# Queries of five B heads in buffers of their own, placed in the A units; three output-weight splits placed earlier

## The chip, the cores and the metric

The kernel runs on the 8 cores of one Trainium2 chip. Its time is the device time in microseconds of the slowest core. PE is the matrix engine (TensorE), DVE the vector engine, ACT the scalar engine, POOL is GpSimd, and SP is the queue that issues most DMAs.

## The reference, cut to what matters

One step of a hybrid decoder layer in fp32: RMSNorm, one input projection, three kinds of mixers, an output projection, RMSNorm and a residual, then an MLP. The part that matters here are two groups of attention heads:

```
A: 6 heads x 64, three strided patterns (128,1) (512,4) (2048,16), merged by softmax denominators
B: 6 query heads, 2 kv heads x 64, window 128, with a learned sink per head
s = einsum(q, k) * SCALE + bias(table, distance);  o = softmax(s) @ v
mix = concat([o_a, o_b, o_c]);   h = mix @ w_out          # 1024 x 1024
```

Beside the 2048 prompt tokens, each of 8 samples has 8 new tokens that attend to cached keys and values.

## The kernel before

Each core computes 256 prompt tokens and 8 sample tokens. Matrix products are exact to fp32 by parts: every operand is split into a high part (ACT rounds it, `w_hi`, `q_hi`) and a low part (DVE subtracts the high part from the source, `w_lo`, `q_lo`), and PE multiplies hi by hi, lo by hi and hi by lo.

The program has stages: input products (to about 184 us), attention, output product (`out`, eight weight tiles), `up`, `down`. Weights come in tiles of 128x1024 (512 KB). SP loads each into one of 4 places of `raw`; ACT and DVE split it into one of 3 places of a ring (`w_hi`, `w_lo`), and PE uses it. The helper is `split_ring(FIRST_OUT + j)` for out tile j.

Attention is a list `ATT` of 25 units: units 0 to 7 are A heads 0 to 3, two halves each (t = 0 and 1); unit 8 is the decode unit (the sample's tokens against the cache); units 9 to 12 are A heads 4 and 5; units 13 to 24 are the six B heads, two halves each. Heads are numbered through: 0 to 5 are A, 6 to 11 are B. Every engine walks the units in a loop, and works on different units in one pass n:

- PE: scores of unit n (L1024, and L1035 for A), turn (transposes by the identity) of unit n-2 (L1059, L1065), weighing with the values of unit n-3 (L1087, L1095). `pick_rows` (L1103) stands in pass 21.
- ACT: exponential of unit n-1 (L1361), `copy_near` of unit n-2 (L1371, the turned probabilities from PSUM to `pt_near`), then the placing of queries, then a split.
- DVE: `copy_far` and reciprocal for unit n-2, sink (L1703) and bias addition with a running least value (L1706, L1712) for unit n, placing, `take_out` of unit n-3 (L1755, into `mix`), split.
- POOL: `mask_bias(head)` (L765 to L771) readies the bias of a head from the rows that SP loads.

A turn waits for the copy of the unit before it, since both use one PSUM bank. Engines run their instructions in the order of the program.

Before PE can score a head, its queries are placed: ACT copies the head's 64 rows of `q` to both halves of the partitions of `q_hi` (two instructions, L1322), DVE computes `q_lo` (two, L1618); for A heads ACT then spreads them (L1331). `q_hi` and `q_lo` have two slots, head % 2, so head h + 2 can be placed only when head h is scored. `heads_placed(n)` says which head is placed in pass n on ACT, and one pass later on DVE:

```python
return [head_of(n) + 2] if ATT[n][0] != "dec" and ATT[n][2] == 1 and head_of(n) + 2 < len(HEADS) else []
```

So heads 7 to 11 are placed in ACT's passes 12, 14, 16, 18 and 20. The weights of out 0 and out 1 are split in ACT's passes NU - 4 = 21 and NU - 2 = 23 and DVE's 22 and 24; out 2 is split at the head of the output stage. SP loads out 0 and out 1 as soon as the decode scores are done (they free `raw`), then the bias rows of heads 5 to 11, each of which waits for a mask, and then out 2 and out 3.

Of the kernel before, what the change touches and what calls it, by code (L numbers as in the profile page):

```python
# [13 lines left out]
P = 128  # L14
# [72 lines left out]
def f32(ap):  # L87
    return ap.bitcast(F32)
# [107 lines left out]
def head_of(n):  # L196
    return HEADS.index((ATT[n][0], ATT[n][1]))
# [44 lines left out]

def heads_placed(n):

    return [head_of(n) + 2] if ATT[n][0] != "dec" and ATT[n][2] == 1 and head_of(n) + 2 < len(HEADS) else []


def build(nc, d):
# [10 lines left out]
    def sb(stack, name, shape, dt=F32):  # L259
        return stack.enter_context(nc.sbuf_tensor(name, shape, dt))  # L260
# [101 lines left out]
    dec_kb = sb(keep, "dec_kb", [P, BWIN])  # L362
    dec_vb = sb(keep, "dec_vb", [P, KVW])
    own_mask = sb(keep, "own_mask", [QROWS, AH, HD])
    keep.close()
    sb(three, "three_place", [P, LATE_PAD // 4])
    m_hi = sb(three, "m_hi", [P, DB, TOK], F32R)
# [57 lines left out]
    dec_compacted = sem("dec_compacted")  # L425
    q_hi_done = sem("q_hi_done")
    q_lo_done = sem("q_lo_done")
    q_spread = sem("q_spread")
    scored = sem("scored")
    biased = sem("biased")  # L430
# [100 lines left out]
    def q_place(head):  # L531

        kind, h = HEADS[head]
        return h // 2 + (0 if kind == "a" else 3), slice((h % 2) * HD, (h % 2 + 1) * HD)

    N_CONST = 6
    N_ATT = 2
    N_FAR_ROWS = 4
# [7 lines left out]
    with ctx, nc.Block() as block:  # L546

        @block.sync
        def _(sp):
# [86 lines left out]
            load_bias(4)  # L636

            sp.wait_ge(scored, parts_before(DEC_AT + 1))
            for j in range(2):
                load(("out", j))  # L640
            for head in range(5, len(HEADS)):
                load_bias(head)
            load(("out", 2))
            load(("out", 3))

            sp.wait_ge(weighed, NU)
            sp.wait_ge(o_taken, NU)
# [168 lines left out]
        def _(pe):  # L816
# [161 lines left out]
            def score(n):  # L978
                kind, h, t = ATT[n]
                p = parts_before(n)  # L980
                if p < ACC:

                    pe.wait_ge(acc_taken, len(FIRST_ENTRIES) - ACC + p + S_PARTS[kind])
                if kind == "dec":
                    pe.wait_ge(dec_in, 16 * N_DEC)
                    pe.wait_ge(dec_placed, AH)

                def bank(i):
                    if p + i >= 4:
                        pe.wait_ge(biased, p + i - 3)  # L990
                    return s_ps[(p + i) % 4]

                if kind == "dec":
                    keys = raw[:].rearrange("p s c -> p (s c)")[:, 0:3 * DEC_KEYS].rearrange("p (b n) -> p b n", b=3)
                    for i, (c0, w) in enumerate(DEC_CHUNKS[0:3]):
                        out = bank(i)[0:QROWS, :]
                        cached = min(w, DEC_KEYS - c0)
                        for b in range(3):
                            last = pe.matmul(out[:, 0:cached], dec_q[:, b, :, :].rearrange("p t h -> p (t h)"), keys[:, b, c0:c0 + cached],  # L999
                                             start=(b == 0), stop=(b == 2))  # L1000
                        if w > cached:
                            for b in range(3):
                                last = pe.matmul(out[:, cached:w], dec_q[:, b, :, :].rearrange("p t h -> p (t h)"), new_kt[:, b, :],
                                                 start=(b == 0), stop=(b == 2))
                        last.then_inc(scored, 1)
                    out, qb = bank(3)[0:QROWS, :], dec_q[:, 3, :, :].rearrange("p t h -> p (t h)")
                    pe.matmul(out[:, 0:BWIN], qb, dec_kb[:], start=True, stop=True)
                    pe.matmul(out[:, BWIN:BWIN + DEC_T], qb, new_kt[:, 3, :], start=True, stop=True).then_inc(scored, 1)
                    return
                head = head_of(n)  # L1010
                s = head % 2
                if t == 0:
                    pe.wait_ge(q_lo_done, 2 * (head + 1))
                    if kind == "a":
                        pe.wait_ge(q_spread, 2 * (head + 1))
                    if head == 0:
                        pe.wait_ge(k_lo_done, 2 * LAST_K)
                parts = [part[:, s, t, :] for part in (q_hi, q_lo)]
                first = 2 * (1 - t)
                keys = (k_near[:, h, :, :] if kind == "a" else kb_hl[:, h // (BH // KVH), :, :])[:, first:first + NEAR // P, :]  # L1020
                keys = keys.rearrange("p b n -> p (b n)")
                out = bank(0)[:, 0:NEAR]
                for x, part in enumerate(parts):
                    last = pe.matmul(out, part[:, 3 * HALF_I:], keys, start=(x == 0), stop=(x == 1))  # L1024
                last.then_inc(scored, 1)
                if kind == "a":

                    out = bank(1)
                    if n == 0:
                        pe.wait_ge(edge_copied, 2)  # L1030
                    width = far_width(t)
                    for c in range(2):
                        far = k_far[:, h, 1 - c, 0:width]
                        for x, part in enumerate(parts):
                            last = pe.matmul(out[:, 0:width], part[:, c * HALF_I:c * HALF_I + P], far, start=(c == 0 and x == 0),  # L1035
                                             stop=(c == 1 and x == 1))
                    last.then_inc(scored, 1)
# [169 lines left out]
        def _(act):  # L1207
# [102 lines left out]
            def place_queries(head):  # L1310

                block_, rows = q_place(head)
                if head == 0:

                    act.wait_ge(acc_done, KEYS_DONE)
                    act.wait_ge(att_zeroed, 3)
                if head >= 2:
                    act.wait_ge(scored, parts_before(last_unit(head - 2) + 1))
                frm = q[rows, block_, 0:OWN].rearrange("p (c t i) -> p t c i", t=2, c=2)
                for x in range(2):  # L1320
                    to = q_hi[x * HD:(x + 1) * HD, head % 2, :, :].rearrange("p t (c i) -> p t c i", i=HALF_I)
                    nc.scalar.copy(to[:, :, 3:, :], frm).then_inc(q_hi_done, 1)  # L1322

            def spread_queries(head):

# [52 lines left out]
            for n in range(NU + 2):  # L1378
                if 0 <= n - 1 < NU:
                    exp(n - 1)  # L1380
                if 0 <= n - 2 < NU:
                    copy_near(n - 2)
                    for head in heads_placed(n - 2):
                        spread_queries(head)
                if n < NU:
                    for head in heads_placed(n):
                        place_queries(head)
                if n in (NU - 4, NU - 2):

                    act.wait_ge(weighed, DEC_AT + 1)  # L1390
                    act.wait_ge(dec_compacted, 2)
                    split_ring(FIRST_OUT + (n - NU + 4) // 2)


            act.wait_ge(weighed, NU)
# [22 lines left out]
                inverse_root([norm_rstd[:, norm, :]], [norm_log[:, norm, :]], [stat[norm % 2][:, 0:TOK]], (norm_log_done, norm + 1), norm_ready)  # L1418

            for j in range(DB):  # L1420
                split_ring(FIRST_OUT + j + 2)
                e = ENTRY["out", j]
                act.wait_ge(acc_done, e + 1)
                take_norm_square(0, j, acc[e % ACC][:, 0:TOK])
# [39 lines left out]
        def _(dve):  # L1464
# [145 lines left out]
            def place_queries(head):  # L1610
                block_, rows = q_place(head)
                frm = q[rows, block_, 0:OWN].rearrange("p (c t i) -> p t c i", t=2, c=2)
                at = slice(rows.start, rows.start + HD)
                dve.wait_ge(q_hi_done, 2 * (head + 1))
                hi = f32(q_hi[at, head % 2, :, :]).rearrange("p t (c i) -> p t c i", i=HALF_I)[:, :, 3:, :]
                for x in range(2):
                    to = q_lo[x * HD:(x + 1) * HD, head % 2, :, :].rearrange("p t (c i) -> p t c i", i=HALF_I)
                    nc.vector.tensor_tensor(to[:, :, 3:, :], frm, hi, ALU.subtract).then_inc(q_lo_done, 1)  # L1618

            split_lo(("xo", 0))  # L1620
            sum_squares(("xo", 0))
# [136 lines left out]
            for n in range(NU + 4):  # L1758
                if 0 <= n - 2 < NU:
                    copy_far(n - 2)  # L1760
                    invert(n - 2)
                if n < NU:
                    add_bias(n)
                if 0 <= n - 1 < NU:
                    for head in heads_placed(n - 1):
                        place_queries(head)
                if 0 <= n - 3 < NU:
                    take_out(n - 3)
                if n in (NU - 3, NU - 1):

                    dve.wait_ge(o_taken, DEC_AT + 1)
                    split_ring(FIRST_OUT + (n - NU + 3) // 2)


            dve.wait_ge(mix_hi, 1)
# [25 lines left out]
                taken(nc.vector.tensor_scalar(to, take(ENTRY[entry])[:, 0:TOK], gains[:, gain, entry[1]:entry[1] + 1], None, ALU.mult))  # L1801

            for j in range(DB):
                split_ring(FIRST_OUT + j + 2)
                gained(0, m[:, j, :], ("out", j), 1)
            split_ring(FIRST_UP + 2)
            dve.wait_ge(x_again, 16)
# [207 lines left out]
```

## Time and profile before

| | us |
|---|---|
| median of 3 runs | 506.32 |
| lowest, highest | 505.32, 506.75 |
| the profiled execution | 506.14 |
| its span on the slowest core (core 0) | 504.3 |
| spans of the other cores | 500.1 to 503.2 |
| PE busy in the span | 489.0 |
| DVE, ACT, POOL busy | 282.5, 231.7, 112.4 |

The span runs from the first to the last instruction of a core; the device time has about 1.8 us around it. Busy times of PE are modelled at their ends, so an idle time in brackets can be shorter than the delay it belongs to. All times in rows are us from the start of the core's own span.

### The profile page before, as it was taken

To read this page: it belongs to the slowest core of one execution; us is meant where nothing else is said; L and a number is where in the kernel's file an instruction comes from. 1 tells how busy PE (TensorE), PEld (TensorE's weight loads), DVE (VectorE), ACT (ScalarE), POOL (GpSimd) and SP (SyncE) were. 2 spreads that over 40 slices of the span, in tenths; PEclk is the share of its full clock that TensorE was granted. 3 is DMA by queue.
4 is the path that set the end of the run, shared out by engine and by line. 5 is a ranking of instruction groups with operands and counts; after the bars stand their busy time and mean duration, and the time that the engine had idled before them with its cause. 6 is when DMAs were issued, how large, how long until landed. Compare 5 with 4: busy or idle time off the path is not lost.

```text
span 504.3 us, 9184 instructions; the slowest of 8 cores (500.1 to 504.3 us)
## 1 busy us (share of the span) xinstructions
PE 489.0 (97%) x3623; PEld 454.8 (90%) x3623; DVE 282.5 (56%) x552; ACT 231.7 (46%) x429; POOL 112.4 (22%) x180
## 2 busy tenths in 40 slices
PE   9999999999999999999999999998999999999992
PEld 9999999877899978685899989998999999999992
DVE  3779622892356567363776577543655544544534
ACT  5557302540144357342685456744756634334321
POOL 0011078112132135212310210422443310000000
PEclk9999999999999999999989999999999999999997
DMA  6787520740032517241314895999756555555602
GB/s 175 216 245 245 150 78 2 148 122 11 13 90 60 188 28 180 71 133 31 63 71 147 247 226 155 264 233 251 273 171 184 200 170 174 199 171 181 197 2 86
DMA packets 28428, 73.73 MB, mean 146 GB/s; under 512 B 11021, under 2 KB 13663, under 8 KB 27696
## 3 DMA queue, kind: packets, MB, share of 16 engines
q1 hardware_dynamic: 26640, 70.99, 48.6%
q0 software_dynamic: 1744, 2.15, 1.9%
q8 instruction: 29, 0.48, 0.4%
q14 instruction: 15, 0.12, 0.1%
HBM read 70.63 MB, written 8.68 MB: 157 GB/s over the span
## 4 chain that ended last, share of the span: by engine, by line
PE 87%; DMA 5%; DVE 3%; ACT 2%; issue 1%; DVEq 0%; POOL 0%; ACTq 0%; POOLq 0%
PE bank L824 23%; PE bank L825 22%; PE bank L826 22%; DMA raw<-in_w 5%; PE bank L947 3%; PE squares L1087 2%; PE squares L1095 2%; PE bank L1024 2%; PE bank L1059 2%; PE squares L1079 1%; PE bank L999 1%; PE bank L1035 1%; ACT w_hi L1242 1%; DVE w_lo L1487 1%; PE bank L1065 1%
## 5 line engine op out<-in xcount | busy, mean ns | idle before, releaser
L1487 DVE TENSOR_TENSOR w_lo<-raw,w_hi 128x1024 fp32r<-128x1024 f32 x85 | 103.9, 1224 | 81.2 <-ACT w_hi L1242 81.1
L1242 ACT CAST w_hi<-raw 128x1024 fp32r<-128x1024 f32 x85 | 88.7, 1046 | 89.9 <-PE bank L826 67.5
L824 PE MATMUL bank<-m_hi,w_hi 128*128 128x264 f32 x320 | 92.1, 288 | 3.3 <-DVE w_lo L1487 2.6
L825 PE MATMUL bank<-m_lo,w_hi 128*128 128x264 f32 x320 | 90.7, 283 | 0.0
L826 PE MATMUL bank<-m_hi,w_lo 128*128 128x264 f32 x320 | 90.6, 283 | 0.0
L824 PE MATMUL bank<-a_hi,w_hi 128*128 128x264 f32 x256 | 72.6, 284 | 0.0
L825 PE MATMUL bank<-a_lo,w_hi 128*128 128x264 f32 x256 | 72.5, 283 | 0.0
L826 PE MATMUL bank<-a_hi,w_lo 128*128 128x264 f32 x256 | 72.5, 283 | 0.0
L824 PEld LDWEIGHTS bank<-m_hi,w_hi 128*128 128x128 f32 x320 | 60.3, 188 | 5.0 <-issue 4.2
L825 PEld LDWEIGHTS bank<-m_lo,w_hi 128*128 128x128 f32 x320 | 60.3, 188 | 0.0
L826 PEld LDWEIGHTS bank<-m_hi,w_lo 128*128 128x128 f32 x320 | 60.0, 188 | 0.0
L811 POOL TENSOR_TENSOR a_lo<-act_sq,a_hi 128x264 fp32r<-128x264 f32 x32 | 32.0, 1001 | 78.8 <-ACT a_hi L1440 78.8
L825 PEld LDWEIGHTS bank<-a_lo,w_hi 128*128 128x128 f32 x256 | 48.2, 188 | 0.0
L824 PEld LDWEIGHTS bank<-a_hi,w_hi 128*128 128x128 f32 x256 | 48.2, 188 | 0.0
L826 PEld LDWEIGHTS bank<-a_hi,w_lo 128*128 128x128 f32 x256 | 48.0, 187 | 0.0
L824 PE MATMUL bank<-near_hi,w_hi 128*128 128x264 f32 (+2 forms) x144 | 42.5, 295 | 0.0
L825 PE MATMUL bank<-near_lo,w_hi 128*128 128x264 f32 (+2 forms) x144 | 42.0, 291 | 0.0
L826 PE MATMUL bank<-near_hi,w_lo 128*128 128x264 f32 (+2 forms) x144 | 41.9, 291 | 0.0
L824 PEld LDWEIGHTS bank<-near_hi,w_hi 128*128 128x128 f32 x144 | 27.3, 189 | 0.2 <-DVE w_lo L1487 0.2
L825 PEld LDWEIGHTS bank<-near_lo,w_hi 128*128 128x128 f32 x144 | 27.3, 189 | 0.1
L826 PEld LDWEIGHTS bank<-near_hi,w_lo 128*128 128x128 f32 x144 | 27.2, 189 | 0.0
L805 POOL TENSOR_TENSOR norm_sum<-norm_sum,square 128x264 f32<-128x264 f32 x12 | 9.1, 761 | 78.6 <-ACT square L1414 78.6
(237 smaller groups left out, 999.4 us busy)
## 6 DMA issues: line engine op xcount, KB each, us to landing
raw<-in_w SPq DMA_DIRECT2D x92, 512.0 KB, 4.2
out_o_a_k_s<-in_cache_a_k SPq DMA_DIRECT2D x8, 382.5 KB, 10.3
out_o_a_v_s<-in_cache_a_v SPq DMA_DIRECT2D x8, 382.5 KB, 13.7
bias_raw<-bias_source SPq DMA_DIRECT2D x24, 96.0 KB, 4.8
raw<-in_dec_k SPq DMA_DIRECT2D x1, 1920.0 KB
dec_v<-in_dec_v SPq DMA_DIRECT2D x1, 1920.0 KB, 10.6
bias_raw<-bias_source SPq DMA_DIRECT2D x12, 104.0 KB, 6.6
x<-in_xq SPq DMA_DIRECT2D x1, 1056.0 KB, 6.4
```

Of the source, the lines that this page charges most:

```text
L805: nc.gpsimd.tensor_tensor(norm_sum[:, norm, :], norm_sum[:, norm, :], frm, ALU.add).then_inc(norm_summed, 1)
L811: nc.gpsimd.tensor_tensor(a_lo[:, f, :], act_sq[:, f % 2, :], f32(a_hi[:, f, :]), ALU.subtract).then_inc(a_lo_done, 1)
L824: pe.matmul(out, w[0], x[0], start=first, stop=False)
L825: pe.matmul(out, w[0], x[1], start=False, stop=False)
L826: return pe.matmul(out, w[1], x[0], start=False, stop=last)
L947: pe.matmul(out[:, 0:P], mean_of[:], mean_of[:], start=True, stop=True)
L1024: last = pe.matmul(out, part[:, 3 * HALF_I:], keys, start=(x == 0), stop=(x == 1))
L1059: last = pe.transpose(tn_ps[:, i * P:(i + 1) * P], prob[:, n % 3, i * P:(i + 1) * P], ident[:])
L1087: last = pe.matmul(out[:, 0:HD], pt_near[:, n % 2, i * P:(i + 1) * P], v_near[:, i + 2 * (1 - t), cols], start=(i == 0), stop=(kind == "b" ...
L1095: last = pe.matmul(out[rows, 0:HD], pt_far[0:keys, n % 2, i * P:(i + 1) * P][:, rows], v_far[0:keys, 1 - c, i, cols], start=False, stop=(i ...
L1242: last = nc.scalar.copy(half(w_hi, unit), raw_of(unit))
L1487: last = nc.vector.tensor_tensor(half(w_lo, unit), raw_of(unit), f32(half(w_hi, unit)), ALU.subtract)
```

## The change

Heads 7 to 11 get buffers of their own, `b_hi` and `b_lo` (one slot each), which hold just the 128 query columns that B needs. With that, placing them waits for no earlier head. They are placed in the first half (t = 0) of A heads 1 to 5: ACT's passes 2, 4, 6, 9 and 11, and DVE's one later. Head 6 and the A heads stay as they were. Out 0, 1 and 2 are split in ACT's passes 13, 15 and 17 (DVE: 14, 16, 18), and the output stage starts without a split. SP loads out 0 to 3 together, ahead of the bias rows of heads 5 to 11. The number and the shapes of all instructions stay.

```diff
 def heads_placed(n):
-    return [head_of(n) + 2] if ATT[n][0] != "dec" and ATT[n][2] == 1 and head_of(n) + 2 < len(HEADS) else []
+    kind, h, t = ATT[n]
+    if kind != "a":
+        return []
+    if t == 1:
+        return [h + 2] if h + 2 <= AH else []
+    return [AH + h] if h else []
+
+FIRST_SPLITS = (13, 15, 17)
...
+    sb(keep, "bias_raw_place", [P, 2287])
+    b_hi = sb(keep, "b_hi", [P, BH - 1, 2, P], F32R)
+    b_lo = sb(keep, "b_lo", [P, BH - 1, 2, P], F32R)
...
             sp.wait_ge(scored, parts_before(DEC_AT + 1))
-            for j in range(2):
+            for j in range(4):
                 load(("out", j))
             for head in range(5, len(HEADS)):
                 load_bias(head)
-            load(("out", 2))
-            load(("out", 3))
...
                 if t == 0:
-                    pe.wait_ge(q_lo_done, 2 * (head + 1))
+                    if head > AH:
+                        pe.wait_ge(b_lo_done, 2 * (head - AH))
+                    else:
+                        pe.wait_ge(q_lo_done, 2 * (head + 1))
...
+                whole = [part[:, head - AH - 1, t, :] for part in (b_hi, b_lo)] if head > AH else [part[:, 3 * HALF_I:] for part in parts]
...
-                if head >= 2:
+                if 2 <= head <= AH:
                     act.wait_ge(scored, parts_before(last_unit(head - 2) + 1))
...
-                if n in (NU - 4, NU - 2):
+                if n in FIRST_SPLITS:
                     act.wait_ge(weighed, DEC_AT + 1)
                     act.wait_ge(dec_compacted, 2)
-                    split_ring(FIRST_OUT + (n - NU + 4) // 2)
+                    split_ring(FIRST_OUT + FIRST_SPLITS.index(n))
...
             for j in range(DB):
-                split_ring(FIRST_OUT + j + 2)
+                if j:
+                    split_ring(FIRST_OUT + j + 2)
...
-                if n in (NU - 3, NU - 1):
+                if n - 1 in FIRST_SPLITS:
                     dve.wait_ge(o_taken, DEC_AT + 1)
-                    split_ring(FIRST_OUT + (n - NU + 3) // 2)
+                    split_ring(FIRST_OUT + FIRST_SPLITS.index(n - 1))
```

ACT from the decode unit's copy on, passes 10 to 14, before (the change's lines are numbered 23 higher there):

```order
L1369 COPY dec_pt<-bank 128x480
L1322 CAST q_hi<-q 64x2x128 x2
L1361 ACTIVATE prob,total<-prob,low 128x736
L1371 COPY pt_near<-bank 128x384
L1361 ACTIVATE prob,total<-prob,low 128x800
L1371 COPY pt_near<-bank 128x384
L1322 CAST q_hi<-q 64x2x128 x2
L1361 ACTIVATE prob,total<-prob,low 128x736
L1371 COPY pt_near<-bank 128x384
L1361 ACTIVATE prob,total<-prob,low 128x385
L1371 COPY pt_near<-bank 128x384
L1322 CAST q_hi<-q 64x2x128 x2
```

The same place in the change:

```order
L1392 COPY dec_pt<-bank 128x480
L1345 CAST q_hi<-q 64x2x128 x2
L1384 ACTIVATE prob,total<-prob,low 128x736
L1394 COPY pt_near<-bank 128x384
L1345 CAST b_hi<-q 64x256 x2
L1384 ACTIVATE prob,total<-prob,low 128x800
L1394 COPY pt_near<-bank 128x384
L1384 ACTIVATE prob,total<-prob,low 128x736
L1394 COPY pt_near<-bank 128x384
L1265 CAST w_hi<-raw 128x1024
L1384 ACTIVATE prob,total<-prob,low 128x385
L1394 COPY pt_near<-bank 128x384
```

The pair for head 11 now stands in pass 11, head 7's has left pass 12, out 0's split stands in pass 13, and pass 14 has no placing.

DVE at passes 3 and 4, before and in the change:

```order
L1712 ISA prob,low<-bank,bias_far,low 128x352
L1712 ISA low 128x1
L1755 TENSOR_SCALAR mix<-squares,inverse 128x64
L1728 COPY pt_far<-bank 32x128
L1729 COPY pt_far<-bank 128x384
```

```order
L1738 ISA prob,low<-bank,bias_far,low 128x352
L1738 ISA low 128x1
L1644 TENSOR_TENSOR b_lo<-q,b_hi 64x256 x2
L1781 TENSOR_SCALAR mix<-squares,inverse 128x64
L1754 COPY pt_far<-bank 32x128
```

The low parts of head 7's queries now stand ahead of the taking of unit 0's output and of `copy_far` of unit 2.

## Rows read from the trace of the kernel before

**Rows 1.** Page, part 1: busy us (share of the span) and instructions of each engine.
```profile
PE 489.0 (97%) x3623; PEld 454.8 (90%) x3623; DVE 282.5 (56%) x552; ACT 231.7 (46%) x429; POOL 112.4 (22%) x180
```

**Rows 2.** Cores view: span and mean granted clock, of the slowest core and of core 5.
```profile
core 0: 504.3 us, clock 0.990
...
core 5: 503.2 us, clock 0.995
```

**Rows 3.** Timeline, PE, core 5: start, us, instruction, count [idle before, releaser].
```profile
249.84 0.42 PE L1024 MATMUL bank<-kb_hl,q_hi 128*128 128x384 f32 x1
...
251.19 0.42 PE L1024 MATMUL bank<-kb_hl,q_hi 128*128 128x384 f32 x1
...
252.03 0.52 PE L1059 MATMUL bank<-ident,prob 128*128 128x128 f32 x3 [0.26 <-ACT pt_near L1371]
...
252.98 0.42 PE L1024 MATMUL bank<-kb_hl,q_hi 128*128 128x384 f32 x1
...
255.99 0.42 PE L1024 MATMUL bank<-kb_hl,q_hi 128*128 128x384 f32 x1
...
257.46 1.50 PE L1103 MATMUL bank<-pick,om 48*128 48x8 f32 x12
...
262.99 0.44 PE L947 MATMUL bank<-mean_of 128*128 128x128 f32 x2
263.82 0.52 PE L1059 MATMUL bank<-ident,prob 128*128 128x128 f32 x3 [0.39 <-ACT pt_near L1371]
...
270.27 0.36 PE L824 MATMUL bank<-m_hi,w_hi 128*128 128x264 f32 x1
```

**Rows 4.** Timeline, ACT, core 5, in the B units.
```profile
249.96 0.83 ACT L1322 CAST q_hi<-q 64x256 fp32r<-64x256 f32 x2
250.81 0.62 ACT L1361 ACTIVATE prob<-prob,low 128x385 f32<-128x385 f32 x1
...
251.43 0.46 ACT L1371 COPY pt_near<-bank 128x384 f32<-128x384 f32 x1
...
257.94 1.04 ACT L1242 CAST w_hi<-raw 128x1024 fp32r<-128x1024 f32 x1
```

**Rows 5.** Timeline, DVE, core 5, in the B units.
```profile
250.07 0.28 DVE L1755 TENSOR_SCALAR mix<-squares,inverse 128x64 f32<-128x64 f32 x1 [0.32 <-PE squares L1087]
...
250.47 0.62 DVE L1706 CUSTOM_DVE_ANT_0 prob<-bank,bias_far,minus_sinks 128x384 f32<-128x384 f32 x1
...
251.13 0.87 DVE L1618 TENSOR_TENSOR q_lo<-q,q_hi 64x256 fp32r<-64x256 f32 x2
...
260.69 1.22 DVE L1487 TENSOR_TENSOR w_lo<-raw,w_hi 128x1024 fp32r<-128x1024 f32 x1
```

**Rows 6.** Timeline, core 5, in the A units: ACT (two rows) and DVE (one).
```profile
191.75 0.97 ACT L1361 ACTIVATE prob<-prob,low 128x800 f32<-128x800 f32 x1 [1.07 <-DVE low L1712]
...
222.98 0.96 ACT L1361 ACTIVATE prob<-prob,low 128x800 f32<-128x800 f32 x1 [0.19 <-DVE low L1712]
...
196.04 0.28 DVE L1728 COPY pt_far<-bank 32x128 f32<-32x128 f32 x1 [1.29 <-PE bank L1065]
```

**Rows 7.** Core 0: one window (busy of each engine, PEclk, DMA), then PE's timeline.
```profile
260.00:262.00 2.00, 2.00 (x11) 2.00 (x10) 0.81 (x4) 1.08 (x3) 0.00 (x0) 0.50 0.00 0
...
257.53 1.50 PE L1103 MATMUL bank<-pick,om 48*128 48x8 f32 x12
...
271.89 0.36 PE L824 MATMUL bank<-m_hi,w_hi 128*128 128x264 f32 x1
```

**Rows 8.** Timeline, core 0: the queue of SP, then POOL.
```profile
215.82 0.83 SPq L570 DMA_DIRECT2D raw<-in_w  x2
...
225.46 0.50 POOL L765 COPY bias_near<-bias_raw 128x384 f32<-128x384 f32 x1 [14.29 <-DMA bias_raw<-bias_source]
```

**Rows 9.** Timeline, core 0: POOL and DVE at the first queries.
```profile
177.28 1.23 POOL L770 TENSOR_TENSOR bias_far<-bias_raw,mask_far 128x416 f32<-128x416 f32 x1
...
177.59 2.29 DVE L1618 TENSOR_TENSOR q_lo<-q,q_hi 64x256 fp32r<-64x256 f32 x2
```

More of the change, by code:

```diff
@@ L427, in build @@
     q_lo_done = sem("q_lo_done")
+    b_hi_done = sem("b_hi_done")
+    b_lo_done = sem("b_lo_done")
     q_spread = sem("q_spread")
@@ L534, in q_place, with whole_queries @@
         return h // 2 + (0 if kind == "a" else 3), slice((h % 2) * HD, (h % 2 + 1) * HD)
+    def whole_queries(head, hi, lo, x):
+        if head > AH:
+            hi, lo = (part[x * HD:(x + 1) * HD, head - AH - 1, :, :].rearrange("p t (c i) -> p t c i", i=HALF_I) for part in (b_hi, b_lo))
+            return hi, lo
+        hi, lo = (part[x * HD:(x + 1) * HD, head % 2, :, :].rearrange("p t (c i) -> p t c i", i=HALF_I)[:, :, 3:, :] for part in (hi, lo))
+        return hi, lo
     N_CONST = 6
@@ L1012, in score @@
                 if t == 0:
-                    pe.wait_ge(q_lo_done, 2 * (head + 1))
+                    if head > AH:
+                        pe.wait_ge(b_lo_done, 2 * (head - AH))
+                    else:
+                        pe.wait_ge(q_lo_done, 2 * (head + 1))
                     if kind == "a":
@@ L1022, in score @@
                 out = bank(0)[:, 0:NEAR]
-                for x, part in enumerate(parts):
-                    last = pe.matmul(out, part[:, 3 * HALF_I:], keys, start=(x == 0), stop=(x == 1))
+                for x, part in enumerate(whole):
+                    last = pe.matmul(out, part, keys, start=(x == 0), stop=(x == 1))
                 last.then_inc(scored, 1)
@@ L1320, in place_queries @@
                 for x in range(2):
-                    to = q_hi[x * HD:(x + 1) * HD, head % 2, :, :].rearrange("p t (c i) -> p t c i", i=HALF_I)
-                    nc.scalar.copy(to[:, :, 3:, :], frm).then_inc(q_hi_done, 1)
+                    to, _ = whole_queries(head, q_hi, q_lo, x)
+                    nc.scalar.copy(to, frm).then_inc(b_hi_done if head > AH else q_hi_done, 1)
             def spread_queries(head):
@@ L1612, in place_queries @@
                 frm = q[rows, block_, 0:OWN].rearrange("p (c t i) -> p t c i", t=2, c=2)
-                at = slice(rows.start, rows.start + HD)
-                dve.wait_ge(q_hi_done, 2 * (head + 1))
-                hi = f32(q_hi[at, head % 2, :, :]).rearrange("p t (c i) -> p t c i", i=HALF_I)[:, :, 3:, :]
+                if head > AH:
+                    dve.wait_ge(b_hi_done, 2 * (head - AH))
+                else:
+                    dve.wait_ge(q_hi_done, 2 * (head + 1))
+                hi, _ = whole_queries(head, q_hi, q_lo, rows.start // HD)
                 for x in range(2):
-                    to = q_lo[x * HD:(x + 1) * HD, head % 2, :, :].rearrange("p t (c i) -> p t c i", i=HALF_I)
-                    nc.vector.tensor_tensor(to[:, :, 3:, :], frm, hi, ALU.subtract).then_inc(q_lo_done, 1)
+                    _, to = whole_queries(head, q_hi, q_lo, x)
+                    nc.vector.tensor_tensor(to, frm, f32(hi), ALU.subtract).then_inc(b_lo_done if head > AH else q_lo_done, 1)
             split_lo(("xo", 0))
@@ L1803, in _ @@
             for j in range(DB):
-                split_ring(FIRST_OUT + j + 2)
+                if j:
+                    split_ring(FIRST_OUT + j + 2)
                 gained(0, m[:, j, :], ("out", j), 1)
```

## The prediction

> **What bounds the kernel now.** Part 1 of the page comes first: PE is busy for 489.0 of the 504.3 us of the span (97%), and no other engine for more than 56% [rows 1]. A change that moves work of ACT and DVE, as this one does, can only give back what PE spends waiting or at a low clock, about 15 us in the whole program. The view of the cores comes next, since the time is that of the slowest core: core 0 has 504.3 us at a mean clock of 0.990, core 5 has 503.2 us at 0.995 [rows 2]. The profiled execution took 506.14 us, its span and 1.84 us around it; the median of three runs is 506.32, 0.18 above it. I take the sum against 506.14 and add the 0.18 at the end.
>
> The timeline of PE then shows the B units, undisturbed on core 5. One loop pass (scores of unit n, turn of unit n-2, weighing of unit n-3) takes 251.19 - 249.84 = 1.35 us when nothing waits [rows 3]. Three places are longer. The pass at 251.19 ends at 252.98, 1.79 us, so 0.44 us are lost, and the turn at 252.03 names ACT's copy of `pt_near` as its releaser. The two passes from 252.98 to 255.99 take 3.01 us in place of 2.70: 0.31 lost. The turn at 263.82 was idle for 0.39 us, again until `pt_near` [rows 3]. Together that is **1.14 us**. It is not ACT's copy that is long: in front of it on ACT stands, in every second unit, the placing of a later head's queries, 0.83 us, or near the end the hi part of an output weight, 1.04 us [rows 4]; DVE has 0.87 us and 1.22 us for the lo parts in the same places [rows 5].
>
> **The change, part by part.**
> *The placings.* Five heads' placings leave the B units (heads 7 to 11; before, passes 12, 14, 16, 18 and 20 on ACT and one later on DVE): 0.83 us of ACT and 0.87 us of DVE each [rows 4, 5]. They go to passes 2, 4, 6, 9 and 11 on ACT, one later on DVE, where a pass of PE lasts two to three times as long. Their cover there is idle time. On ACT the tightest places are pass 2, where 1.07 us were idle ahead of the exponential at 191.75, and pass 9, where 0.19 us were idle ahead of that at 222.98 [rows 6]. The first swallows 0.83. The second is pushed back by 0.83 - 0.19 = 0.64 us, but its output is turned only in PE's pass 11, with all of pass 10 and its decode transposes ahead of it; I cost it at nothing, and if that cover were gone it would be 0.64. On DVE the tightest is the placing in pass 3: 0.87 us into 1.29 us idle ahead of 196.04 [rows 6]. Bound from above: if every one of the five delayed PE by what ACT lacks in pass 9, 3.2 us; the rows are far from that, and I take 0.
>
> What could lengthen that placing is GpSimd. In the first placing DVE's pair took 2.29 us in place of 0.87, while GpSimd's mask addition beside it took 1.23 [rows 9, 5]. A pair that is 1.42 us longer would end 1.0 us past the idle of 1.29 us; PE turns what follows from it two passes later, so this too is covered. The Trainium skill (SBUF — State Buffer, "Who interferes with whom") states that a VectorE instruction with two SBUF inputs contends with a GpSimd instruction that reads SBUF, and that whoever issues first holds the shared ports for the whole instruction. By that rule, rows 9 agree, and it speaks against the change, since placings and splits have both inputs in SBUF.
>
> *The splits.* Those of out 0 and out 1 leave passes 21 and 23 and go to 13 and 15; out 2's leaves the output stage and goes to 17. So the third stall (0.39) has nothing left in front of it. Passes 18 to 24 hold neither placings nor splits on ACT. But DVE's splits, in passes 14, 16 and 18, are 1.22 us where placings were 0.87. Pass 16: DVE takes unit 13's output at 250.07 and starts the next bias 0.40 later [rows 5]. With the split between them the bias of unit 17 starts at 250.07 + 0.40 + 1.22 = 251.69, ends 0.62 and a read later at 252.4; the exponential takes 0.62 to the start of the copy, the copy 0.46 [rows 4, 5]: 253.5. PE, no longer held at 252.03, wants to turn in pass 19, at 251.19 + 1.35 + 0.43 = 252.97. That is **0.5 us** of new stall. The same in pass 21 (split of out 2) is smaller, as PE is by then 0.5 later, but DVE is behind as well; I take 0.3, between nothing and 0.5. So the stage loses 1.14 us before and 0.5 + 0.3 = 0.8 after: **0.3 us gained**. From both sides: all stalls gone and no new ones, -1.1; each of the two new stalls longer by 0.5 (one GpSimd copy of 0.50 us, the nearest such row [rows 8], ahead of DVE's split), +0.7.
>
> *Out 2's split* leaves the output stage for nothing: PE runs there without waits from 270.27 on [rows 3], and what is late next (out 3's split) waits for the same ring place as before.
>
> *SP's queue.* All four loads now stand ahead of the bias rows of head 5. Two of them (1.05 MB) and the bias rows took from 215.82 to 225.46 [rows 8], at most 9.6 us; two more add at most the same in proportion, some 5 to 8 us, so that GpSimd masks head 5 from 230 to 233 on. DVE would wait there, beside PE's weighing of the cached values, which stands in PE's pass 11, two passes ahead of the turn that needs this bias. Price nothing; without that cover, up to 5 us.
>
> Sum: 506.14 - 0.3 = 505.84, and with 0.18, **506.0 us** against 506.32.
>
> **The rivals.**
> *All stalls gone and the clock with them* (faster). On core 0 the clock was 0.50 in the window from 260 to 262, the lower level of 1.2 GHz, after small matmuls of 48 rows; from those at 257.53 to the first output product core 0 took 14.36 us, core 5 from 257.46 took 12.81, so the dip costs 1.55 us, and without it the slowest core would be core 5, 1.1 us lower [rows 2, 3, 7]. Fewer waits around the picking may spare it: 506.3 - 1.1 - 1.1 = 504.1. For it: it was one core of eight. Against: new stalls land just ahead of the picking. The Trainium skill (TensorE: Matmul & The Clock Gate, "What's actually happening") says that activity is what releases the throttle; by that rule this goes either way with where the stalls stand.
>
> *The placings go, the stalls stay*: the change does not do what it says, since the splits take their place on DVE to the full and the new stalls come to the old 1.1: 506.3, within 0.3. Nothing but the 0.3 of the sum speaks against it.
>
> *DVE becomes the bound ahead of the picking* (slower). GpSimd's masks for heads 9 to 11 run in the same passes as the three splits. If each of three splits waits for one GpSimd instruction and PE waits with it, 1.5 us come on top, less the 0.3 gained; with the clock then falling on the slowest core in nearly every run, 0.5 more on the median (an estimate, a third of the 1.55): 506.3 + 1.5 - 0.3 + 0.5 = 508.0. It decides from the point where DVE's passes 14 to 18 take more than PE's 1.35 us on average, which at 1.2 us of own work and a split in every second one they nearly do.
>
> *The bias rows are late*: only if the load of four weights took over 15 us, then up to 5 us; 511. The rate read above speaks against it.
>
> **How the numbers follow.** About 0.3%, 1.5 us, is what a measurement of this kernel can tell from no change. My forecast (506.0) has 0.47, the stalls that stay 0.22, the faster rival 0.19, DVE as the bound 0.10, late bias rows 0.02. Faster by over 0.3% means under 504.8: the faster rival, 0.19. Slower means over 507.84: 0.10. The rest, 0.71, is no change. The range takes in the faster rival's 504.1 and the bound above (+0.7 on 506.3, and 0.5 of spread between runs): 504.1 to 507.5.
>
> **What would show it.** Right: in the B units PE's passes of 1.35 us with one or two stalls near passes 19 and 21 and none after the picking; DVE's gaps in the A units filled without a longer pass of PE; the output stage starting 0.2 to 0.5 us after the picking sooner on undisturbed cores. Wrong: a pass of PE in the A units that is longer than before; PE waiting for DVE's `low`, `b_lo` or `mix` in B; GpSimd's mask of head 5 named as a releaser; a clock under 1.00 on more cores than one after the picking.

## The result, and the profile after

The change makes the kernel slower by a little: 508.37 us median (22 runs) against 506.9 (18 runs) for the kernel before beside it, a ratio of 1.0029 with an interval of 1.0017 to 1.0041. Runs in which the cores of one die had a lower clock for long, or whose time was over 1.5% above the fastest of their kernel, are left out of all medians, ratios and means here. A later repeat gave 508.43 against 507.22, 1.0018 (1.0006 to 1.0031). The forecast was 506.0, with a range up to 507.5. The profiled execution took 507.28, its slowest core 505.5 of it.

The page's part 1 answers to [rows 1]: PE does the same work in the same time, and POOL has 4.0 us more with the same 180 instructions.

```profile
PE 488.7 (97%) x3623; PEld 454.8 (90%) x3623; DVE 285.3 (56%) x552; ACT 231.8 (46%) x429; POOL 116.4 (23%) x180
```

The cores view answers to [rows 2]. Two cores are faster than any before, and three are slower than core 0 was.

```profile
core 0: 500.0 us, clock 0.993
core 1: 504.7 us, clock 0.989
core 2: 499.8 us, clock 0.993
core 3: 504.7 us, clock 0.990
core 4: 503.8 us, clock 0.995
core 5: 503.8 us, clock 0.993
core 6: 505.5 us, clock 0.993
```

PE's timeline on core 5, undisturbed here too, answers to [rows 3] (start, us, instruction, idle before and its releaser).

```profile
252.42 0.42 PE L1047 MATMUL bank<-kb_hl,b_hi 128*128 128x384 f32 x1
...
253.26 0.52 PE L1082 MATMUL bank<-ident,prob 128*128 128x128 f32 x3 [0.25 <-ACT pt_near L1394]
...
254.21 0.42 PE L1047 MATMUL bank<-kb_hl,b_hi 128*128 128x384 f32 x1
...
255.56 0.42 PE L1047 MATMUL bank<-kb_hl,b_hi 128*128 128x384 f32 x1
...
256.42 0.52 PE L1082 MATMUL bank<-ident,prob 128*128 128x128 f32 x3 [0.26 <-ACT pt_near L1394]
...
257.48 1.50 PE L1126 MATMUL bank<-pick,om 48*128 48x8 f32 x12
...
263.03 0.44 PE L966 MATMUL bank<-mean_of 128*128 128x128 f32 x2
263.31 0.49 PE L1082 MATMUL bank<-ident,prob 128*128 128x128 f32 x3
...
269.73 0.36 PE L843 MATMUL bank<-m_hi,w_hi 128*128 128x264 f32 x1
```

The three old stalls are gone: the turn at 263.31 follows its predecessor at once. Two new ones stand in passes 19 (254.21 - 252.42 = 1.79 us for 1.35) and 21 (turn at 256.42, released by ACT's copy). Pass 21, from 255.56 to the next scores at 258.92, takes 3.36 us with the picking in it; before it took 2.90 (from 255.99). From the picking to the first output product it is now 269.73 - 257.48 = 12.25 us, before 12.81 [rows 3]. Up to here the places are as forecast; the sizes follow below.

The rest is in the cores. PE of core 1 after the same stall of 0.26 us and the same picking:

```profile
256.06 0.52 PE L1082 MATMUL bank<-ident,prob 128*128 128x128 f32 x3 [0.26 <-ACT pt_near L1394]
...
257.12 1.63 PE L1126 MATMUL bank<-pick,om 48*128 48x8 f32 x12
258.69 0.69 PE L1047 MATMUL bank<-kb_hl,b_hi 128*128 128x384 f32 x1
...
272.53 0.36 PE L843 MATMUL bank<-m_hi,w_hi 128*128 128x264 f32 x1
```

Its score matmul takes 0.69 us in place of 0.42, and the output stage begins 272.53 - 257.12 = 15.41 us after the picking, 3.2 more than on core 5. The windows (length, then busy us and instructions of PE, PEld, DVE, ACT and POOL, then PEclk, DMA share, GB/s) say why: first core 1, then core 6, then core 5.

```profile
256.00:258.00 2.00, 1.94 (x17) 1.91 (x17) 0.91 (x5) 1.60 (x5) 0.00 (x0) 1.00 0.00 0
258.00:260.00 2.00, 2.00 (x11) 1.88 (x11) 0.27 (x1) 0.00 (x0) 0.00 (x0) 0.59 0.00 0
260.00:262.00 2.00, 2.00 (x10) 1.96 (x9) 0.76 (x5) 1.08 (x3) 0.00 (x0) 0.50 0.00 0
262.00:264.00 2.00, 2.00 (x11) 1.95 (x10) 0.63 (x2) 1.07 (x3) 0.00 (x0) 0.50 0.01 4
```

```profile
256.00:258.00 2.00, 1.74 (x16) 1.51 (x14) 1.28 (x10) 1.91 (x6) 0.00 (x0) 1.00 0.00 0
258.00:260.00 2.00, 2.00 (x14) 1.88 (x14) 0.19 (x2) 0.10 (x2) 0.00 (x0) 0.79 0.00 0
260.00:262.00 2.00, 2.00 (x11) 2.00 (x10) 0.81 (x5) 1.08 (x3) 0.00 (x0) 0.50 0.00 0
262.00:264.00 2.00, 2.00 (x16) 1.87 (x15) 1.17 (x8) 1.09 (x3) 0.00 (x0) 0.86 0.01 4
```

```profile
256.00:258.00 2.00, 1.74 (x15) 1.55 (x14) 1.27 (x10) 1.91 (x6) 0.00 (x0) 1.00 0.03 8
258.00:260.00 2.00, 2.00 (x18) 1.94 (x17) 0.42 (x1) 0.15 (x2) 0.00 (x0) 1.00 0.00 0
260.00:262.00 2.00, 2.00 (x18) 1.96 (x18) 1.36 (x8) 1.73 (x5) 0.00 (x0) 1.00 0.02 4
```

On cores 1 and 6 the granted clock sits at 0.50 for a while, the 1.2 GHz level; on core 5 it stays at 1.00. Below, such a stretch is called a fall. The clock of cores 1, 3 and 6 fell around the picking or just after it, that of one core of eight before [rows 7]. A fall costs 1.6 us (cores 3 and 6: both 13.8 us from picking to output) or 3.2 (core 1). Cores 5 and 6 have the same idle time ahead of it (1.74 us busy of 2.00) and only core 6 falls, so the same rows can end with a fall or without one. I take it as a chance that each core has.

### The profile page after: what moved, and what is told of

It reads as the page before. It is cut to its first block, busy times and chain, and to the rows that moved or that the text cites. A ratio compares the mean times of both kernels' runs of the same rounds, so it can differ in the third digit from the quotient of the medians.

```text
span 505.5 us, 9186 instructions; the slowest of 8 cores (499.8 to 505.5 us)
## 1 busy us (share of the span) xinstructions
PE 488.7 (97%) x3623; PEld 454.8 (90%) x3623; DVE 285.3 (56%) x552; ACT 231.8 (46%) x429; POOL 116.4 (23%) x180
## 4 chain that ended last, share of the span: by engine, by line
PE 87%; DMA 5%; DVE 4%; ACT 2%; issue 1%; DVEq 0%; POOL 0%; ACTq 0%; POOLq 0%
PE bank L843 23%; PE bank L844 22%; PE bank L845 22%; DMA raw<-in_w 5%; PE bank L966 3%; PE squares L1110 2%; PE squares L1118 2%; PE bank L1047 2%; PE bank L1082 1%; PE squares L1102 1%; PE bank L1018 1%; PE bank L1058 1%; DVE w_lo L1511 1%; ACT w_hi L1265 1%; PE bank L1088 1%
## 5 line engine op out<-in xcount | busy, mean ns | idle before, releaser
L843 PE MATMUL bank<-a_hi,w_hi 128*128 128x264 f32 x256 | 72.6, 284 | 0.0
```

What stands on the lines that cost most here:

```text
L843: pe.matmul(out, w[0], x[0], start=first, stop=False)
```

## The experiments

Two theories stood. By the clock theory the new stall right ahead of the picking makes TensorE's clock fall on more cores, and the slowest of eight decides. By the other, the time is lost elsewhere: in the placings among the A units, or in the loads moved to the front of SP's queue, which shift what `up` waits for. All four kernels ran on one chip, beside one set of runs of the kernel before. The second column gives the median, in brackets the number of runs in it, and the ratio to before. The third is the time from the first score to the picking plus that from the picking to the first output product on cores without a fall (the commonest value of the eight), against before; spans are means over the runs.

| kernel | time us (runs), ratio | stage, cores without a fall | mean core span | slowest core span | share of cores with mean clock under 0.9925 | fell behind the picking, profiled run |
|---|---|---|---|---|---|---|
| before | 507.22 (23) | 0 (72.9 + 12.8) | 503.49 | 505.50 | 0.18 | 1 of 8 |
| the change | 508.37 (22), 1.0029 | -0.4 (73.1 + 12.2) | 503.52 | 506.52 | 0.56 | 3 of 8 |
| after_again | 508.43 (12), 1.0018 | -0.4 (73.1 + 12.2) | 503.62 | 506.52 | 0.51 | 3 of 8 |
| placings_only | 506.48 (9), 0.9988 | -0.7 (72.2 + 12.8) | 502.73 | 504.68 | 0.24 | 1 of 8 |
| splits_only | 509.93 (5), 1.0049 | +1.2 (74.7 + 12.2) | 504.84 | 507.90 | 0.33 | 2 of 8 |
| early12 | 506.33 (10), 0.9992 | -0.9 (72.6 + 12.2) | 502.80 | 505.09 | 0.26 | 1 of 8 |

(The change's own row is from its first comparison.) The share in the sixth column is a rough count, since a core's mean clock also holds a stretch near the end of the program: of the change's profiled cores, 2 has 0.993 without a fall and 6 has 0.993 with one. A fall can also come elsewhere: on core 0 of `after_again` the clock was 0.62 and 0.52 in the windows from 352 to 356, in the `up` stage.

**after_again**: the change once more, unaltered, as the yardstick of the others.

> The changed kernel once more, beside the others on one chip. Clock theory: the second of its two B-unit stalls (0.3 us, PE's turn in pass 21) stands right ahead of the twelve small picking products, and together they let TensorE's clock fall to 1.2 GHz on more of the 8 cores than before (3 of 8 in its profile against 1 of 8, 1.6 us each, 3.2 where it stays low for two stretches). Then the time is 1 to 2 us over the kernel before, the picking-to-first-output-product stretch is 12.3 us on undisturbed cores (12.8 before) and 13.8 or 15.4 on the others. Load theory: the earlier loads lengthen the waits for w_lo in the up stage, on all cores, by about 1 us; then the stretch from the first output product to the first down product is longer than the 127.1 to 129.8 us of before also on cores whose clock did not fall.

508.43 us, 1.0018 (1.0006 to 1.0031). The loss is small but there again; cores 3 and 4 needed 15.4 us and core 7 13.8 from picking to output, the other five 12.2.

**placings_only**: the change with the splits and the loads back where they were.

```diff
-FIRST_SPLITS = (13, 15, 17)
+FIRST_SPLITS = (21, 23)
...
-            for j in range(4):
+            for j in range(2):
                 load(("out", j))
             for head in range(5, len(HEADS)):
                 load_bias(head)
+            load(("out", 2))
+            load(("out", 3))
...
-                if j:
-                    split_ring(FIRST_OUT + j + 2)
+                split_ring(FIRST_OUT + j + 2)
```

> The changed kernel's B buffers and placings in the A units; splits and loads of the output weights as before. Clock theory: no stall is left ahead of the picking (the only one, 0.4 to 0.7 us, stands in pass 25, where keep-clock products stand beside it), so the clock falls on no more cores than before, and the time is 0 to 1 us under the kernel before. Load theory: loads are as before, so the up stage is as before, and again 0 to 1 us under. A time above before by 1 us or more speaks against both and for the placings themselves (passes of the A units that are longer).

506.48 us, 0.9988 (0.9976 to 1.0001): not slower, and just short of proven faster. PE's timeline on core 5 shows passes of 1.35 us from 251.13 up to the pass of the picking, and the stall behind the picking still there:

```profile
253.83 0.42 PE L1049 MATMUL bank<-kb_hl,b_hi 128*128 128x384 f32 x1
...
255.19 0.42 PE L1049 MATMUL bank<-kb_hl,b_hi 128*128 128x384 f32 x1
...
256.66 1.50 PE L1128 MATMUL bank<-pick,om 48*128 48x8 f32 x12
...
263.02 0.52 PE L1084 MATMUL bank<-ident,prob 128*128 128x128 f32 x3 [0.38 <-ACT pt_near L1396]
```

The placings among the A units cost nothing that shows and gain 0.7 us in the stage: the loss of the change comes with its splits or their loads.

**splits_only**: the change with the buffers and placings of before, the splits in 13, 15 and 17 kept.

```diff
-    kind, h, t = ATT[n]
-    if kind != "a":
-        return []
-    if t == 1:
-        return [h + 2] if h + 2 <= AH else []
-    return [AH + h] if h else []
+    return [head_of(n) + 2] if ATT[n][0] != "dec" and ATT[n][2] == 1 and head_of(n) + 2 < len(HEADS) else []
```

> Splits of out 0 to 2 in passes 13, 15, 17 and all four loads together, but B queries placed as before in two slots. Clock theory: splits and placings now share the passes 14 to 20 of DVE, so PE has stalls in passes 18, 19, 20 and 21, some 2 us in all, most of it ahead of the picking, and the clock falls on half of the cores or more: 1.5 to 3.5 us over before. Load theory: loads as in the change, so the up stage's loss of about 1 us is here too, and 1 us more from the stalls: 1.5 to 2.5 over, with few cores at the low clock.

509.93 us, 1.0049 (1.0036 to 1.0063), on five runs. With both jobs in the same passes DVE holds PE up, as in the third rival: PE waits four times, twice for the low parts of queries that stand behind a split. Core 5, PE, then DVE:

```profile
251.38 0.52 PE L1060 MATMUL bank<-ident,prob 128*128 128x128 f32 x3 [0.25 <-ACT pt_near L1372]
253.00 0.44 PE L1025 MATMUL bank<-kb_hl,q_hi 128*128 128x384 f32 x1 [0.49 <-DVE q_lo L1620]
255.18 0.52 PE L1060 MATMUL bank<-ident,prob 128*128 128x128 f32 x3 [0.21 <-ACT pt_near L1372]
257.06 0.44 PE L1025 MATMUL bank<-kb_hl,q_hi 128*128 128x384 f32 x1 [0.75 <-DVE q_lo L1620]
```

```profile
254.03 1.53 DVE L1489 TENSOR_TENSOR w_lo<-raw,w_hi 128x1024 fp32r<-128x1024 f32 x1
...
256.15 0.86 DVE L1620 TENSOR_TENSOR q_lo<-q,q_hi 64x256 fp32r<-64x256 f32 x2
```

Passes 18 and 20 take 2.46 and 2.68 us on this core. So the two halves of the change are not a sum of two gains: the placings have to go for the splits to fit. This kernel also speaks against the simplest form of the clock theory. It has by far the most idle time on PE ahead of the picking, and half of the cores or more were expected to fall; only 0.33 of its cores are low, and 2 of 8 fell in the profile. Its waits are in passes 18 and 20 and right ahead of the scores of pass 21; pass 21 itself, with the picking, is 2.93 us on seven cores, free of a stall (3.35 on core 4, where no wait shows and the clock fell).

**early12**: the same change with the splits in passes 12, 13 and 14, where a pass of PE is still 2.2 to 4.0 us.

```diff
-FIRST_SPLITS = (13, 15, 17)
+FIRST_SPLITS = (12, 13, 14)
```

> The changed kernel with the three splits in ACT's passes 12, 13 and 14 in place of 13, 15 and 17. Clock theory: at most one stall of 0.4 us is left, in pass 17 or 18, and none in passes 19 to 21, so the stretch ahead of the picking is full; the clock falls on fewer cores than in the change, undisturbed cores gain 0.3 to 0.6 us more, and the time is 1 to 3 us under the change, under the kernel before as well. Load theory: loads as in the change, so it stays 0.5 to 1 us over before.

506.33 us, 0.9992 (0.9963 to 1.0021; wide, since one of its ten runs took 512.41). Against the kernel before the interval shows no difference. Against the change it is one: nine of the ten runs took 507.37 or less, eleven of the twelve of `after_again` 507.87 or more. Buffers, placings, loads and out 2's early split are all as in the change; one line of pass numbers gives back 2.1 us of the change's median. Core 1, PE:

```profile
250.47 0.42 PE L1047 MATMUL bank<-kb_hl,b_hi 128*128 128x384 f32 x1
251.25 0.52 PE L1082 MATMUL bank<-ident,prob 128*128 128x128 f32 x3 [0.18 <-ACT pt_near L1394]
252.20 0.42 PE L1047 MATMUL bank<-kb_hl,b_hi 128*128 128x384 f32 x1
253.55 0.42 PE L1047 MATMUL bank<-kb_hl,b_hi 128*128 128x384 f32 x1
254.90 0.42 PE L1047 MATMUL bank<-kb_hl,b_hi 128*128 128x384 f32 x1
256.38 1.50 PE L1126 MATMUL bank<-pick,om 48*128 48x8 f32 x12
```

One short stall in pass 18 (252.20 - 250.47 = 1.73 us), and pass 21 is back at 257.81 - 254.90 = 2.91. The slowest core is 1.4 us earlier than with the change (505.09 against 506.52).

**What the table says together.** The mean core follows the stage sum in the kernels without a stall in pass 21: -0.8 for -0.7, +1.35 for +1.2, -0.7 for -0.9. The change alone does not: its mean core is at +0.0 where its stages give -0.4, and falls are large enough to make up the difference (in the profiled runs 6.4 us in eight cores, 0.8 each, against 0.2 before).

The slowest core is nearly always one with a low clock. Over the 22 runs of the change, the cores with a mean clock under 0.9925 have a mean span of 505.05 us and the others 501.56, and the slowest core is of the first kind in 21 runs. In `after_again` it is in 12 of 12, in the kernel before in 13 of 23.

The theory of the loads does not hold: `early12` has the change's loads and not its time. From the first output product to the first `down` product the change needs 127.7 to 131.0 us, mean 129.6; that is longer than the 127.1 to 129.8 of before, mean 129.0, as this theory wanted. But `placings_only`, with the old loads, needs 128.4 to 130.7, mean 129.9. Why this stretch was shortest in the one profile of before stays open.

What sets off the falls is not fully shown. Where pass 21 held the stall, 6 of 15 profiled cores fell. Where it did not, 3 of 25 fell; these 25 are the cores of before (stalls in passes 18 and 20), `placings_only` (none ahead of the picking), `early12` (one at most, in pass 18), and core 4 of the change, whose pass 21 took 3.05 us. With the longer stalls of `splits_only` just before that pass, 2 of 8 fell. These counts are small. The three groups fit "a stall in the pass of the picking", but `early12` took away the stall of pass 19 too, and no experiment moved the picking itself away from the stall, put work of PE in the place of the idle time, or took one split of three alone.

## Why the prediction was wrong, step by step

*The base*: 0.6 of the 2.4 us between 506.0 and 508.37 is none of the change's doing. The sum started from a median of three runs, 506.32; over 18 runs the kernel before had 506.9. From that base the forecast would have been 506.6 and its range would have ended at 508.1, still under the result.

*The B units, 0.3 gained*: right in kind and a little small. The new stall in pass 19 was priced at 0.5 and is 0.44; that in pass 21 was priced at 0.3 and is 3.36 - 2.90 = 0.46. Two thirds of it, 0.31, come from one GpSimd copy ahead of DVE's third split (last section), which the prediction had as a bound and not in its sum. Of the old ones, the third was under-priced at 0.39, its bracket. The turn came 0.83 us after the matmul at 262.99 [rows 3], and now comes 263.31 - 263.03 = 0.28 after it, so 0.55 was lost. Together 1.30 before and 0.90 after: 0.4, as the stages of the table have it.

*The placings, at nothing*: right. `placings_only` is at -0.7 us in the stage, which is the two old stalls ahead of the picking (0.44 and 0.31) and nothing else. DVE's pair for the first B head took 0.87 us at its tightest place, not the 2.29 of [rows 9].

*Out 2's split and SP's queue, at nothing*: right for the queue. The four loads are issued in one go, the bias rows right behind, and GpSimd masks head 5 from 228.28, 3.7 us later than on the same core before (224.58) and 1.7 ahead of the span given (230 to 233), with no wait of PE behind it. The out split left the output stage, and nothing took its place there.

Rows of core 5, SP's queue and POOL of the change, then POOL before:

```profile
215.58 1.77 SPq L591 DMA_DIRECT2D raw<-in_w  x4
217.40 0.68 SPq L602 DMA_DIRECT2D bias_raw<-bias_source  x1
```

```profile
228.28 0.50 POOL L784 COPY bias_near<-bias_raw 128x384 f32<-128x384 f32 x1 [15.84 <-DMA bias_raw<-bias_source]
```

```profile
224.58 0.50 POOL L765 COPY bias_near<-bias_raw 128x384 f32<-128x384 f32 x1 [11.69 <-DMA bias_raw<-bias_source]
```

*The step that failed is the clock.* The sum was made on core 5, where the clock does not fall, and set against the time of the slowest core as if each core kept its own clock history. The fall of core 0 [rows 7] was read as the mishap of one core, which could at best be spared. In the runs a low clock can come on any core, on 0.18 of all with the kernel before, and the time is the worst of eight. The prediction priced the new stall of pass 21 by its length alone (0.3) and put the falls that its sum keeps at no change, though it said itself that new stalls land just ahead of the picking, and named more cores with a low clock as a sign of being wrong. The share of low cores went from 0.18 to over 0.5 and the slowest core from 505.50 to 506.52: +1.0 us that had no term, where the stage alone would give -0.4. The runs show that the falls come with the passes in which the splits stand, since `early12` moves nothing else and has 0.26; that the stall of pass 21 sets them off is the reading that fits best, and is not shown. Only the third rival held such a term, 0.5 us on the median, and it tied it to DVE as the bound, which is not what happened here (that is `splits_only`). The mechanism was thus written down beside the wrong condition, and at half its size. The faster rival tied the falls to the waits around the picking, as the counts do, and had the sign wrong: instead of fewer waits there came one that stands nearer to it.

*The range* ended at 507.5. It took in 0.7 us of longer stalls on a core without a fall and 0.5 of spread. A second and third low core were not in it.

## What to carry to other kernels

When the time is that of the slowest of several cores, make the sum twice: once for a core whose clock stays up, and once for the chance that it falls. Here the slowest core came 1.0 us later, although a core whose clock stayed up gained 0.4 in the stage. Count low-clock cores over all runs, not in one profile. Put moved vector work where a pass of the bound engine is long (here passes 12 to 14), and not merely before the stage that it used to slow; and read a stall from the distance of starts, as the idle time in brackets can be short by some tenths (0.39 for 0.55 here).

## What the runs showed of the hardware

Of POOL's extra 4.0 us, 3.5 are in the copies of 128x256 (8.5 us in twelve on the profiled core, 5.0 before), and the rows show them beside DVE's low parts. Core 5 of the change, POOL, with one copy that has no split beside it for comparison, then DVE:

```profile
228.73 0.40 POOL L785 COPY bias_near<-bias_raw 128x256 f32<-128x256 f32 x1
...
246.53 1.42 POOL L785 COPY bias_near<-bias_raw 128x256 f32<-128x256 f32 x1
...
252.93 0.51 POOL L784 COPY bias_far<-bias_raw 128x384 f32<-128x384 f32 x1 [0.90 <-DVE low L1732]
```

```profile
246.48 1.22 DVE L1511 TENSOR_TENSOR w_lo<-raw,w_hi 128x1024 fp32r<-128x1024 f32 x1
...
252.97 1.53 DVE L1511 TENSOR_TENSOR w_lo<-raw,w_hi 128x1024 fp32r<-128x1024 f32 x1
```

A copy of 0.40 us that starts 0.05 us after a split takes 1.42, and the split its usual 1.22. Where a copy of 0.51 us started 0.04 us ahead of the split, the split took 1.53 in place of 1.22. On core 4 of the change that same copy came later, as its bias rows landed later, and the order was the other way round (POOL, then DVE):

```profile
253.37 1.46 POOL L784 COPY bias_far<-bias_raw 128x384 f32<-128x384 f32 x1 [1.07 <-DMA bias_raw<-bias_source]
```

```profile
253.24 1.22 DVE L1511 TENSOR_TENSOR w_lo<-raw,w_hi 128x1024 fp32r<-128x1024 f32 x1
```

There the copy paid and the split took 1.22. The Trainium skill (SBUF — State Buffer, "Who interferes with whom") has the rule that the prediction named, that the one who issues first keeps the shared ports for its whole instruction; these rows agree with it in both directions.

The order also decides the stall ahead of the picking. Pass 21 took 3.05 us on core 4, 3.35 or 3.36 on the other cores whose clock had not yet fallen in it, and 2.90 before: without the longer split 0.15 of the 0.46 us is left. In `early12` the third split took 1.21 or 1.22 on all cores.

A fall of the clock comes in two lengths here, 1.6 us and 3.2 us of lost time (13.8 or 15.4 us from picking to output for 12.2), and equal rows ahead of it (cores 5 and 6 of the change) end in a fall on one and none on the other. What decides between them stays open.
